# Key sums of squares from two float32r parts, modulation products behind the score maxima, in a hybrid decoder layer

## What was changed

The squares of the keys are written twice by ScalarE: once rounded to float32r (`d_sqh`) and once in float32 (`d_sq`). VectorE subtracts the first from the second into `d_sql` (float32r), at a new place `key_squares` in each head, and `k_sums` adds up two float32r products for each half in place of one float32 product. In heads 0 and 2 `k_sums` moves from step 4 to step 5 of the value tile; in head 2 the value product of the head before moves from step 5 to step 4, and ScalarE's squares of its output ahead of the key norm. Of the eight modulation pairs inside the heads, those that stood ahead of the score maxima (heads 0 and 1) go behind them, and each of heads 0, 1 and 2 now has one there. One earlier pair moves behind `gla_out(0)`.

```diff
--- before.py
+++ after.py
@@ -360,8 +360,10 @@
     d_wT = df.new("d_wT", [P, 8, NQ])
     d_v = df.new("d_v", [P, 8, P])
     d_sq = nc.alloc_sbuf_tensor_at("d_sq", [P, T], F32, offset=BASE + df.at)
+    d_sql = nc.alloc_sbuf_tensor_at("d_sql", [P, T], F32R, offset=BASE + df.at)
     df.at += 4 * T
     d_var = nc.alloc_sbuf_tensor_at("d_var", [P, T], F32, offset=BASE + df.at)
+    d_sqh = nc.alloc_sbuf_tensor_at("d_sqh", [P, T], F32R, offset=BASE + df.at)
     d_rs = nc.alloc_sbuf_tensor_at("d_rs", [P, T], F32, offset=BASE + df.at + 4 * T)
     d_s = df.new("d_s", [P, 2, T])
     d_qs = df.new("d_qs", [P, 3, NQ])
@@ -1049,9 +1051,13 @@
                 pe.wait_ge(s("d_hwT_copied"), h)
             else:
                 pe.wait_ge(s("g_o_copied"), GLA_HEADS)
-            pe.wait_ge(s("d_sqk_ready"), h + 1)
-            for hf in range(2):
-                ins = mm(pX[:, hf * HALF:(hf + 1) * HALF], half_ones[:], d_sq[:, hf * HALF:(hf + 1) * HALF], start=True, stop=True)
+            pe.wait_ge(s("d_sqk_ready"), 2 * h + 1)
+            for n, part in enumerate((d_sqh, d_sql)):
+                if n:
+                    pe.wait_ge(s("d_sql_ready"), h + 1)
+                for hf in range(2):
+                    half = slice(hf * HALF, (hf + 1) * HALF)
+                    ins = mm(pX[:, half], half_ones[:].bitcast(F32R), part[:, half], start=(n == 0), stop=(n == 1))
             ins.then_inc(s("d_ssk_full"), 1)
 
         def values_turned(h):
@@ -1099,9 +1105,9 @@
                 s5_step[step](q)
             if h:
                 halo_total(h - 1)
-            mid = {4: lambda: k_sums(h)}
+            mid = {4 if h % 2 else 5: lambda: k_sums(h)}
             if h:
-                mid |= {5: lambda: values(h - 1), 7: lambda: out_sums(h - 1)}
+                mid |= {4 if h == 2 else 5: lambda: values(h - 1), 7: lambda: out_sums(h - 1)}
             if h == DH - 1:
                 def last_sums():
                     out_sums(h - 1)
@@ -1420,19 +1426,23 @@
             src = full(act, ("dk", h))
             act_(d_k[:], src[:], ACT.Copy).then_inc(free(("dk", h)), 1)
             freed(act, ("dk", h))
+            act_(d_sqh[:], d_k[:], ACT.Square).then_inc(s("d_sqk_ready"), 1)
             act_(d_sq[:], d_k[:], ACT.Square).then_inc(s("d_sqk_ready"), 1)
             for step, q in AFTER_DK[h]:
                 s5_step[step](q)
             if h < DH - 1:
                 high(12 + 2 * h)
+            if h == 2:
+                out_squares(h - 1)
             act.wait_ge(s("d_ssk_full"), h + 1)
             d(act_(d_rs[:], pX[:], ACT.Ln, scale=1.0 / DD, bias=eps_col[:]))
             w()
             act_(d_rs[:], d_rs[:], ACT.Exp, scale=-0.5).then_inc(s("d_rsk"), 1)
             act.wait_ge(s("d_rsk"), 2 * h + 1)
             act_(d_var[:], d_rs[:], ACT.Square).then_inc(s("d_rsk"), 1)
+            if h % 2:
+                out_squares(h - 1)
             if h:
-                out_squares(h - 1)
                 out_rstd(h - 1)
             src = full(act, ("dv", h))
             if h == 0:
@@ -1954,8 +1964,8 @@
         ada_more()
         inner(0)
         in_tables(0)
+        gla_out(0)
         ada_more()
-        gla_out(0)
         inner(1)
         out_tables(0)
         gla_out(1)
@@ -2027,6 +2037,11 @@
             TT(d_wT[:, 0:HKB, 0:HALO], d_e[:, 0:HALO, :].rearrange("p c k -> p k c"), d_e[:, HALO:HC, :].rearrange("p c k -> p k c"),
                ADD).then_inc(s("d_hwT_copied"), 1)
 
+        def key_squares(h):
+
+            dve.wait_ge(s("d_sqk_ready"), 2 * h + 2)
+            TT(d_sql[:], d_sq[:], d_sqh[:].bitcast(F32), SUB).then_inc(s("d_sql_ready"), 1)
+
         for h in range(DH):
             if h:
                 weights(h - 1)
@@ -2044,9 +2059,11 @@
             if h:
                 halo_weights(h - 1)
             if h % 2:
+                key_squares(h)
                 states(h // 2 + 1)
             else:
                 in_tables(h // 2 + 1)
+                key_squares(h)
             if h % 2:
                 ada_more()
             else:
@@ -2058,8 +2075,6 @@
                 out_norm(h - 1)
             if h < DH - 1:
                 low(12 + 2 * h)
-            if h < 2:
-                ada_more()
             if h == DH - 1:
                 in_tables(3)
             if h == 0:
@@ -2071,7 +2086,7 @@
                 TS(nmx[:, j:j + 1], mx[:, j:j + 1], -SLOPES[h], None, MUL).then_inc(s("d_max"), 1)
             if h % 2 == 0:
                 phases(h // 2 + 1)
-            elif h == 1:
+            if h < DH - 1:
                 ada_more()
         out_tables(3)
         weights(DH - 1)
```

## The program it belongs to

```python
def rms_norm(x, g):
    xf = x.astype(jnp.float32)
    y = xf * lax.rsqrt(jnp.mean(xf * xf, axis=-1, keepdims=True) + EPS)
    return (y * g.astype(jnp.float32)).astype(x.dtype)

def diff_attention(q, k, v, q_g, k_g, lq1, lk1, lq2, lk2, subln_g, lambda_init):
    ...
    q = rms_norm(q.reshape(Bn, S, DIFF_HEADS, 2, DIFF_DH), q_g) * DIFF_DH ** -0.5
    k = rms_norm(k.reshape(Bn, S, DIFF_HEADS, 2, DIFF_DH), k_g)
    v = v.reshape(Bn, S, DIFF_HEADS, DIFF_DV)
    ...
    def block(args):
        q_blk, start = args
        s = jnp.einsum('bqhjd,bkhjd->bhjqk', q_blk, k).astype(f32)
        dist = (start + jnp.arange(QBLOCK))[:, None] - k_pos[None, :]
        bias = -slopes[:, None, None, None] * dist.astype(f32)
        s = jnp.where(dist >= 0, s + bias, -jnp.inf)
        p = jax.nn.softmax(s, axis=-1)
        w = p[:, :, 0] - lam * p[:, :, 1]
        return jnp.einsum('bhqk,bkhe->bqhe', w.astype(v.dtype), v)
    ...
    o = rms_norm(o, subln_g) * (1.0 - lambda_init)
    return o.reshape(Bn, S, DIFF_V_COLS)

def reference(x, c, ada_w, ada_b, norm1_g, w_in, ...):
    c_act = jax.nn.silu(c)
    ...
    mod = (c_act @ ada_w[l] + ada_b[l])[:, None, :]
    sh1, sc1, gt1, sh2, sc2, gt2 = jnp.split(mod, 6, axis=-1)
    h = rms_norm(x, norm1_g[l]) * (1.0 + sc1) + sh1
    proj = h @ w_in[l]
    ...
    merged = (g_a * (o_a @ w_branch_gla[l]) + g_b * (o_b @ w_branch_s5[l])
              + g_c * (o_c @ w_branch_diff[l]))
    x = x + gt1 * (merged @ w_out[l])
    h = rms_norm(x, norm2_g[l]) * (1.0 + sc2) + sh2
    x = x + gt2 * conv_gated_mlp(h, ffn_w_up[l], ffn_conv_w[l], ffn_conv_b[l], ffn_w_down[l])
```

## Where the time went without the edit

| | |
|---|---|
| median of the runs | 567.94 us |
| profiled execution, its own time | 568.0 us |
| its span (slowest core, 1) | 566.2 us |
| spans of all cores | 561.8 to 566.2 us |
| PE busy | 551.0 us (97%) |
| VectorE (DVE) busy | 376.1 us (66%) |
| ScalarE (ACT) busy | 222.5 us (39%) |
| granted TensorE clock, core 1 | 0.992 |
| differential heads on core 1, about | 206 to 347 us |

### Its profile

How to read it: one execution, slowest core, us unless ns; L and a number is a source line. 1 busy time by engine, 2 the same in 40 slices (tenths; PEclk the granted TensorE clock), 3 DMA queues, 4 the chain that set the end, 5 groups by cost and what they waited for, 6 DMA issues and landing times.

```text
span 566.2 us, 9551 instructions; the slowest of 8 cores (561.8 to 566.2 us)
## 1 busy us (share of the span) xinstructions
PE 551.0 (97%) x3740; PEld 470.3 (83%) x3740; DVE 376.1 (66%) x933; ACT 222.5 (39%) x366; POOL 65.3 (12%) x122
## 2 busy tenths in 40 slices
PE   8888999999999999999999999999999999999996
PEld 6466778887888887777877888999999999999884
DVE  5699957898795739688684986763033176555783
ACT  3655624531251125344245342323212354333761
POOL 1000000001031100500111101210100013222200
PEclk9898999999999999999999999999999999999999
DMA  7997152723347451634452137776799799999781
GB/s 210 314 328 269 52 172 75 265 71 116 131 110 224 121 187 65 179 114 142 156 160 63 33 113 224 254 223 222 224 298 322 251 317 324 327 326 328 277 292 38
DMA packets 33215, 112.07 MB, mean 198 GB/s; under 512 B 3857, under 2 KB 6609, under 8 KB 32786
## 3 DMA queue, kind: packets, MB, share of 16 engines
q1 hardware_dynamic: 24562, 87.27, 47.2%
q0 software_dynamic: 6848, 22.71, 13.0%
q10 hardware_dynamic: 1760, 1.47, 1.1%
HBM read 107.36 MB, written 2.90 MB: 195 GB/s over the span
## 4 chain that ended last, share of the span: by engine, by line
PE 90%; ACT 3%; DVE 3%; DMA 2%; issue 1%; SPq 0%; DVEq 0%; ACTq 0%
PE pB L701 24%; PE pA L746 12%; PE pB L746 10%; PE pA L701 8%; PE pX L1177 5%; PE pY L746 4%; DMA xT<-in_x 2%; PE pB L760 2%; PE pA L760 2%; PE pY L701 2%; PE pX L701 2%; PE pY L1032 1%; PE pX L1054 1%; PE pX L1002 1%; PE pA L833 1%; PE pY L1074 1%
## 5 line engine op out<-in xcount | busy, mean ns | idle before, releaser
L701 PE MATMUL pB<-h_hi,w_lo 128*128 128x512 f32 x208 | 63.6, 393 | 0.0
L701 PE MATMUL pB<-h_hi,w_hi 128*128 128x512 f32 x176 | 59.6, 419 | 4.0 <-ACT h_hi L1240 3.0
L701 PE MATMUL pB<-h_lo,w_hi 128*128 128x512 f32 x176 | 55.5, 396 | 0.0
L1664 DVE CUSTOM_DVE_ANT_0 ada_ring<-ada_ring,c_bc 128x1024 f32<-128x1024 f32 x34 | 40.2, 1217 | 11.2 <-DMA ada_ring<-in_ada 10.8
L701 PEld LDWEIGHTS pB<-h_hi,w_lo 128*128 128x128 f32 x208 | 39.0, 188 | 8.5
L701 PEld LDWEIGHTS pB<-h_hi,w_hi 128*128 128x128 f32 x176 | 30.6, 188 | 13.9 <-issue 5.1
L701 PEld LDWEIGHTS pB<-h_lo,w_hi 128*128 128x128 f32 x176 | 32.4, 188 | 9.9 <-issue 2.5
L746 PE MATMUL pA<-h_q,w_raw 128*128 128x130 f32 x320 | 39.9, 277 | 0.1
L746 PEld LDWEIGHTS pA<-h_q,w_raw 128*128 128x128 f32 x320 | 37.5, 190 | 2.1 <-issue 1.6
L637 POOL DMA_DIRECT2D ada_ring<-in_ada x16 | 11.6, 723 | 171.0 <-DVE mod_raw L1664 132.1
L746 PE MATMUL pB<-h_q,w_raw 128*128 128x130 f32 x224 | 28.0, 278 | 0.2 <-ACT g_vT L1296 0.2
(11 more groups left out here) (471 smaller groups left out, 1161.8 us busy)
## 6 DMA issues: line engine op xcount, KB each, us to landing
w_raw<-in_w_in SPq DMA_DIRECT2D x52, 512.0 KB, 4.7
w_raw<-in_w_up SPq DMA_DIRECT2D x44, 512.0 KB, 7.4
ada_ring<-in_ada POOLq DMA_DIRECT2D x16, 1024.0 KB, 5.8
down_raw<-in_w_down SPq DMA_DIRECT2D x22, 512.0 KB, 7.8
ada_place<-in_ada SPq DMA_DIRECT2D x6, 1024.0 KB, 23.4
w_raw<-in_w_branch SPq DMA_DIRECT2D x12, 512.0 KB, 5.6
w_raw<-in_w_out SPq DMA_DIRECT2D x8, 512.0 KB, 6.8
xT<-in_x SPq DMA_DIRECT2D x3, 1024.0 KB, 10.7
```

The source lines that it names most:

```text
L701: ins = mm(dst[:, hf * HALF:(hf + 1) * HALF], w[:, k, :], h[:, k, hf * HALF:(hf + 1) * HALF], start=start, stop=stop)
L1664: return v.tensor_tensor_reduce(out=tile, in0=tile, in1=c_bc[:], scale=1.0, scalar=0.0, op0=MUL, op1=ADD, accum_out=mod_raw[:, n:n + 1])
```

## Timing with the edit

Change in run time: +1.8%.

The change made the kernel slower. The ratio of the time after to the time before is 1.0182, with a 95% interval from 1.0127 to 1.0237: some 10 us on 567.94; whether that is more than 2% the interval leaves open. The median of all seven executions after, 584.8 us, is no measure of the change, as three of the seven had a whole die at a lower clock and the ratio leaves these and that of 584.8 us itself out. The three that enter it took 575.31, 575.88 and 582.90 us.

What follows compares the result with a forecast made beforehand. TensorE was taken to bound the stretch, busy nearly without a gap. 567.9 - 3.3 (key sums) + 3.2 (weighting waits) + 0.9 (S5 load) + 0.3 (halo) = 569.0, shaded to 568.4 us, range 565.0 to 571.2.

Steps and rivals of the forecast that it cites:

- The saving: Key sums of four heads: two float32r pairs at 0.91 us replace float32 records at 1.73 us, saving 3.3 us.
- The waits that the moved pair makes directly: Heads 1 and 3: weighting delayed 2.45 us by the pair behind the maxima, TensorE waits about 1.6 us each, 3.2 us.
- head 2's pair: Claimed to have stood, like head 0's, in VectorE's idle time before the score maxima; each of two operations takes 1.22 us.
- the halo of the last head: Last head: no such load is late, but the reloaded ring holds back the halo a little, 0.3 us.
- The late load of the S5 inputs: Head 1: load queued on GpSimd behind the ring's reload, landing near 247.7, costs about 0.9 us more.
- In the second head nothing is lost: Second head: the pairs already waited before the change, so no time was added.
- The prediction's own way to a slower kernel: VectorE's four more subtractions delay finished keys and the input load lands slowest: near 571.5 us, slower but inside 2%.
- shade the sum: Final step: the waits may be overestimates, as each takes the full delay, so 569.0 was lowered to 568.4 us.

## Looking back

### Why the prediction was wrong

The prediction was 568.4 us, no measurable difference; the kernel came out slower by a ratio of 1.0182 (1.0127 to 1.0237), some 10 us.

**The main cause.** In head 0 the pair of modulation products was moved behind the score maxima. GpSimd reloads the ring (the buffer of weight rows that a pair uses up) only when that pair is done, and in its queue the S5 transfers and the Toeplitz loads stand behind the reload. Counted from the start of the heads on core 6, the reload went out 31.1 us in, before 19.0, and the Toeplitz loads 38.0 in, before 27.8. ScalarE's copy of the scan inputs waits for the Toeplitz loads, VectorE's scan for the copy, the Newton step of the second head's keys comes after the scan, and TensorE stood for 4.2 us ahead of that head's value transposes. TensorE's clock then ran at half, and the next 9.5 us of work took 15.3. With that one pair put back the ratio was 1.0002; with the pair left in its new place and only the reload put behind the S5 transfers in GpSimd's queue it was 1.0045, and the wait was gone in both.

**The saving was right.** The prediction took 3.3 us for four heads, from 1.73 us of float32 sums to two float32r pairs. The four float32r records took 0.93 us, and where nothing else waited the stretch of the heads went from 175.1 to 172.0 us: 3.1 us.

**The waits that the moved pair makes directly were right in kind.** The prediction said that a pair behind the maxima of heads 0 and 2 delays the weighting, and took 1.6 us of waiting in each of heads 1 and 3 (its own figures, 2.45 less 0.76, give 1.7). Measured were 0.5 us for the maxima and 0.8 for the weights in each, 1.3. It also said that head 2's pair had stood ahead of the maxima before; head 2 had no pair there, and gained one that head 1 lost. For the halo of the last head it took 0.3 us; three cores waited 0.2 to 0.8 us there and five not at all, while all eight waited 0.2 to 0.5 us for the copy of that head's keys, which the sum did not have.

**The late load of the S5 inputs was seen, but the chain was left off too early.** The prediction said that the reload and the load of the S5 inputs in GpSimd's queue wait for the moved pair, and took 0.9 us. In the changed kernel TensorE waited 0.9 to 1.8 us for that load on four cores, and on the other four not at all. The step that failed is the next one: the Toeplitz loads are behind the same reload, and ScalarE's `s_V` copy waits for them. In the code this is one line, a wait on `Toep_in` in ScalarE's `states`, there because `s_K` and `s_V` lie at the same address. In the trace of before it is no wait: the last Toeplitz load had been issued by 239.3 us, and the copy ran at 246.30. After the change the last load landed 5.1 us behind its issue; with that it would have landed near 244 before, some 2 us ahead of the copy (an estimate). The change made the loads 10 us later.

**"In the second head nothing is lost" was the sentence that broke.** The prediction gave this reason, that the pairs there already waited for the ring. It looked at the ring alone. VectorE works in the order of the program: a late scan delays the Newton step that stands behind it, though the step does not need the scan. DVE's timeline of core 6 after has VectorE idle ahead of head 1's scan work until ScalarE's copy is there:

```profile
251.82 0.69 DVE L1859 TENSOR_TENSOR s_tt<-s_E,s_V 128x512 f32<-128x512 f32 x1 [4.37 <-ACT s_V L1274]
```

Those 4.37 us passed on to the Newton step. The Trainium skill, Perfetto Trace Analysis, section Tensor Engine Instruction (MATMUL, LD_WEIGHTS), says that VectorE, ScalarE and GpSimd take their work strictly in order; this trace agrees, as the Newton step, which needs nothing of the scan, came behind it and those 4.37 us.

**The clock was not in the sum at all.** On core 6 the fall cost 5.8 us, more than the wait ahead of it. With products of ones put into the wait, the keys as late as ever, the granted clock stayed at 1.00 on all cores and the longest stretch of any core went from 186.1 to 181.9 us. The Trainium skill, TensorE: Matmul & The Clock Gate, section HAM oscillation — how this bites in real kernels, describes a TensorE that waits for data and then starts its next work at the lower clock, reckoned there as 1.2 in place of 2.4 GHz; the granted clock of 0.50 behind the wait of 4.2 us agrees.

**The sum for core 6.** Waits grew from 0.7 to 8.0 us, that is 7.3; the sums gave 3.1 back; the clock took 5.8. 7.3 - 3.1 + 5.8 = 10.0, and the stretch grew by 186.1 - 175.1 = 11.0. One us of it has no name. It need not be the clock's: with head 0's pair put back the clock stayed at 1.00, and on four cores 0.7 us were left over in the same way. The cores differ: the six that stood for 2.3 to 4.2 us ahead of the value transposes lost the clock too, and on cores 1 and 3, which stood for 1.5 us, it stayed at 1.00 and the stretch grew by only 4.4 and 4.7 us.

The whole loss of some 10 us is more than the 7.3 of the profiled execution. Of the three executions in the ratio the longest took 582.90 us, with one core at 581.1 us and a mean clock of 0.974, where the lowest mean of any core in the profiled one is 0.985. That fits a longer fall of the clock there, but no trace shows it.

**The prediction's own way to a slower kernel** was that four more subtractions on VectorE delay the finished keys (571.5 us). Late keys were what happened, but not for that reason: the moves without the squares and subtractions had a ratio of 1.0193. And to shade the sum from 569.0 to 568.4, as its waits might be overestimates, went the wrong way.

**The key sums by themselves did not keep their gain.** With all pairs in their old places the kernel was slower than before as well, 1.0049 (1.0027 to 1.0070): on four cores a reload landed late, the pair ahead of head 1's maxima held them back, TensorE waited 1.3 to 3.0 us, and the clock fell. Of the moves the one that took this pair away from head 1 helps: with heads 0 and 2 having their pair ahead of the maxima and head 1 only the one behind, the ratio was 0.9936 (0.9907 to 0.9965), and no core waited longer than 0.4 us in the heads.

### What to carry to other kernels

Before you move an instruction whose completion frees a buffer, follow the queue that refills it: everything behind the refill is delayed too, and so is everything that waits for any of that, to the end of the chain. Look in the code for waits that cost nothing in the trace of before (here a copy that must wait until loads have read a shared address), and for engines that work in order, where a late item holds up a later one that does not need it. When a kernel is bound by TensorE without gaps, price a new wait twice: by its length, and by what the next 10 us would cost at half the clock. A side engine's idle time ahead of a wait is a good place for spare work; the time right behind that wait is a bad one if others are held up there.

### What the runs showed of the hardware

- A single wait of TensorE amid dense work was enough for the granted clock to fall to half, on core 6 from about 265 to 278 us. With the change it fell on the cores that waited 2.3 to 4.2 us there (core 6 the longest) and not on cores 1 and 3 (1.5 us). With the key sums alone it fell on core 5 behind a wait of 2.2 us and on core 4 behind one of 1.3, and with the pair moves alone it stayed at 1.00 on core 3 behind one of 2.6. So the length of the wait alone does not say whether it falls.
- Products of ones into an idle accumulator, 36 records in 4.18 us, kept the clock at 1.00 where TensorE would have waited some 4 us.
- A float32 product of 512 columns left two records and the pair of halves cost 1.73 us; the same sum as two float32r parts cost 0.93 us, with a ScalarE square of 1.06 us and a VectorE subtraction of 1.23 us more per head. These cost no time where the maxima did not wait for a reload (a stretch of 172.0 us).
- The same program took two courses side by side on the eight cores: with the key sums alone the stretch was 172.0 us on three cores and 179.1 on another. The reload of the ring came 5.3 us after its issue on one (core 0) and 8.3 on the other (core 5).
